# Reordering small TensorE products in the first mixing of a fused two-block kernel

## The edit

Three things move. First, the four small decay products and the four products that spread a row over the partitions stood together ahead of kva; now the spread stands between kva's two blocks and the decay behind them, in another bank, and VectorE copies the decay columns later, ahead of g1's first block. Second, modulation part 3 was summed between the first mLSTM product with the state and the second attention product; it is now summed behind wo1, with VectorE's use of it, and the filler there goes from 18 to 13. Third, the last products, copies and splits of attention and mLSTM stand in another order.

```diff
--- before.py
+++ after.py
@@ -412,12 +412,14 @@
 
 
         def part_place(d):
-            return {0: (0, 0), 1: (1, 0), 2: (2, 0), 3: (4, 0), 4: (6, 0), 5: (4, 0), 6: (4, 6), 7: (4, 7),
+            return {0: (0, 0), 1: (1, 0), 2: (2, 0), 3: (2 * (place["wo0"][0] % 2), 0), 4: (6, 0), 5: (4, 0), 6: (4, 6), 7: (4, 7),
                     8: (2, 8), 9: (2, 9), 10: (6, 0), 11: (4, 0)}[d]
 
 
         TURNED = (0, 1, 4, 5, 0, 1)
 
+
+        PART_ORDER = (0, 1, 2, 4, 3, 5, 6, 7, 8, 9, 10, 11)
 
         def part_acc(d):
 
@@ -803,13 +805,12 @@
                                          bias=st[:, 168 + n:169 + n], scale=st[:, 112 + n:113 + n])
                 ins.then_inc(sem("hstd_ready"), 1)
 
-            normalise(0)
+            take_intra(1, 4)
             for i in range(MT):
                 act.wait_ge(sem("ya_turned"), i + 1)
                 act.activation(yah[:, :, i * P:(i + 1) * P], bank[2 + i][:, :].rearrange("p (i n) -> p i n", i=4),
                                ACT.Copy).then_inc(sem("yah_ready"), 1)
-                if i == 0:
-                    take_intra(1, 4)
+            normalise(0)
             split("bm0", slice(0, 1))
             normalise(1)
             split("bm0", slice(1, 2))
@@ -1093,7 +1094,8 @@
             def collect_part(d, gpost=None):
 
                 i, c0 = PARTS[d]
-                dve.wait_ge(sem("piece_done"), d + 1)
+                n = PART_ORDER.index(d) + 1
+                dve.wait_ge(sem("piece_done"), n)
                 at, _ = part_place(d)
                 if d in GATES:
                     for h in range(2):
@@ -1109,7 +1111,7 @@
                     t = slice(c0 // P, c0 // P + 8)
                     ins = TT(modT[:, i, t], bank[at][:, 0:8], bmod[:, i, t], ALU.add)
                 ins.then_inc(sem("piece_used"), 1)
-                dve.wait_ge(sem("piece_used"), d + 1)
+                dve.wait_ge(sem("piece_used"), n)
 
             def gains(u, g, k0=0, k1=8, b=None):
 
@@ -1293,7 +1295,6 @@
 
             dve.wait_ge(sem("cols_turned"), 1)
             step(dve.tensor_copy(st[:, 64:96], bank[7][:, 0:32]))
-            step(dve.tensor_copy(st[:, 96:112], bank[7][:, 32:48]))
 
             for h2 in range(2):
                 dve.wait_ge(sem("bm_spread"), h2 + 1)
@@ -1303,6 +1304,8 @@
                             C("chunk_t").unsqueeze(1).to_broadcast([P, MT, P]), ALU.add))
             dve.nop().then_inc(sem("arg_ready"), 1)
             prepare("kva", slice(5, 6))
+            dve.wait_ge(sem("decay_spread"), 1)
+            step(dve.tensor_copy(st[:, 96:112], bank[6][:, 32:48]))
             prepare("g1", slice(0, 1))
             dve.wait_ge(sem("cossin_ready"), 1)
             dve.wait_ge(sem("qa_out"), 1)
@@ -1437,22 +1440,23 @@
                 TT(ym[:, m, :].rearrange("p (h n) -> p h n", h=HM), intra[:, m, :, 0:128],
                    osig[:, m, :].rearrange("p (h n) -> p h n", h=HM), ALU.mult).then_inc(sem("ym_ready"), 1)
 
+            def split_ya(m):
+                t = slice(m * P, (m + 1) * P)
+                dve.wait_ge(sem("yah_ready"), m + 1)
+                TT(yal[:, :, t], bank[2 + m][:, :].rearrange("p (i n) -> p i n", i=4),
+                   yah[:, :, t].bitcast(fp), ALU.subtract).then_inc(sem("ya_split"), 1)
+
             take_inter(0)
-            collect_part(3)
-            prepare("ba1", slice(0, 1))
             divided(0)
             head_stats(0)
             head_var(0)
             divided(1)
+            split_ya(0)
+            prepare("ba1", slice(0, 1))
+            split_ya(1)
             head_shift(0)
+            take_inter(1)
             prepare("ba1", slice(1, 2))
-            gains(1, v1T[:, v1["g_pre_ffn"][0]:v1["g_pre_ffn"][1]])
-            for m in range(MT):
-                t = slice(m * P, (m + 1) * P)
-                dve.wait_ge(sem("yah_ready"), m + 1)
-                TT(yal[:, :, t], bank[2 + m][:, :].rearrange("p (i n) -> p i n", i=4),
-                   yah[:, :, t].bitcast(fp), ALU.subtract).then_inc(sem("ya_split"), 1)
-            take_inter(1)
             head_stats(1)
             head_var(1)
             weigh_y(0)
@@ -1538,13 +1542,17 @@
                     dve.nop().then_inc(sem(f"pair{place['wo1'][0] % 2}_free"), 1)
                 add_rows(m)
                 dve.nop().then_inc(sem("x_added"), 1)
-                prepare("ff0", slice(m, m + 1))
+                if m:
+                    collect_part(3)
+                    gains(1, v1T[:, v1["g_pre_ffn"][0]:v1["g_pre_ffn"][1]])
+                else:
+                    prepare("ff0", slice(0, 1))
                 dve.wait_ge(sem("x_std"), m + 1)
                 step(dve.reciprocal(st[:, 4 + m:5 + m], st[:, 4 + m:5 + m]))
                 TS(xn[:, m * D:(m + 1) * D], xt[:, m, :], st[:, 4 + m:5 + m], None, ALU.mult)\
                     .then_inc(sem("xn_ready"), 1)
-            prepare("ff0", slice(2, 3))
-            scale_h(1)
+            prepare("ff0", slice(1, 2))
+            scale_h(1, first_half=lambda: prepare("ff0", slice(2, 3)))
 
             for at, name in ((0, "mu_shift_2"), (15, "k_a_2")):
                 a, z = v2[name]
@@ -2117,18 +2125,23 @@
             pe.wait_ge(sem("rows_exp"), 4)
             for m in range(MT):
                 for q, r in enumerate((0, 4, 5, 6)):
-                    tr(bank[7][:, 16 * m + 4 * q:16 * m + 4 * q + 4], rows[0:4, r, m * P:(m + 1) * P], ident[0:4, 0:4])
+                    last = tr(bank[7][:, 16 * m + 4 * q:16 * m + 4 * q + 4], rows[0:4, r, m * P:(m + 1) * P],
+                              ident[0:4, 0:4])
+            last.then_inc(sem("cols_turned"), 1)
+
+            def spread_rows():
+                for h2 in range(2):
+                    for h in range(2):
+                        last = mm(bank[4 + h2][:, 256 * h:256 * h + 256],
+                                  ident[0:4, 2 * h2 + h:2 * h2 + h + 1].to_broadcast([4, P]), rows[0:4, 7, :],
+                                  start=True, stop=True)
+                    last.then_inc(sem("bm_spread"), 1)
+
+            tokens_out("kva", 256, modulated, inside={0: spread_rows})
             for h in range(HM):
-                last = mm(bank[7][:, 32 + 4 * h:36 + 4 * h], ident[0:4, h:h + 1].to_broadcast([4, P]), rows[0:4, 2, 16:20],
+                last = mm(bank[6][:, 32 + 4 * h:36 + 4 * h], ident[0:4, h:h + 1].to_broadcast([4, P]), rows[0:4, 2, 16:20],
                           start=True, stop=True)
-            last.then_inc(sem("cols_turned"), 1)
-
-            for h2 in range(2):
-                for h in range(2):
-                    last = mm(bank[4 + h2][:, 256 * h:256 * h + 256], ident[0:4, 2 * h2 + h:2 * h2 + h + 1].to_broadcast([4, P]),
-                              rows[0:4, 7, :], start=True, stop=True)
-                last.then_inc(sem("bm_spread"), 1)
-            tokens_out("kva", 256, modulated)
+            last.then_inc(sem("decay_spread"), 1)
             features_out("g1", four, modulated)
 
 
@@ -2263,7 +2276,7 @@
 
             pe.wait_ge(sem("state_ready"), 6)
             inter_part(0)
-            part(3)
+            intra_part(1, 4)
             for h in range(HQ):
                 g = h // 4
                 for kb in range(2):
@@ -2278,10 +2291,8 @@
 
             pe.wait_ge(sem(f"pair{place['g3'][0] % 2}_free"), place["g3"][0] // 2 + 1)
             turn_ya(0)
-            pe.wait_ge(sem("piece_used"), 4)
-            intra_part(1, 4)
+            inter_part(1)
             turn_ya(1)
-            inter_part(1)
             pe.wait_ge(sem("ya_split"), 2)
             features_out("ba0", four, (yah, yal))
 
@@ -2301,7 +2312,9 @@
             tokens_out("wo0", 512, merged, by_halves=True)
             part(4)
             rows_out("wo1", merged)
-            turn_h(1, lambda m: xn[:, m * D:(m + 1) * D], "xn_ready", 2, 18, 2 * (place["wo1"][0] % 2))
+            pe.wait_ge(sem(f"pair{place['wo0'][0] % 2}_free"), place["wo0"][0] // 2 + 1)
+            part(3)
+            turn_h(1, lambda m: xn[:, m * D:(m + 1) * D], "xn_ready", 2, 13, 2 * (place["wo1"][0] % 2))
 
             def feed_forward(letter, down, n):
                 names = ITEMS
```

## The program it belongs to

```python
mod = c @ w_ada + b_ada                     # 6 x 1024, the "modulation"
shift_m, scale_m, gate_m, shift_f, scale_f, gate_f = split(mod, 6)
h = rms_norm(x, g_pre_mix) * (1 + scale_m) + shift_m
q_a, k_a, v_a, q_m, k_m, v_m, o_m, i_m, f_m, g_a, g_m = split(h @ w_in)
y_a = sliding_window_attention(rope(q_a), rope(k_a), v_a, sinks)   # 8 heads of 64
h_m = mlstm_chunkwise(silu(conv(q_m)), silu(conv(k_m)), v_m, i_m, f_m)
#     4 heads of 128, chunks of 64; the state of a chunk:
#     C_new = decay * C + (k * exp(a - m_new)).T @ v
y_m = sigmoid(o_m) * head_layer_norm(h_m)
merged = sigmoid(g_a) * (y_a @ w_branch_attn) + sigmoid(g_m) * (y_m @ w_branch_mlstm)
x = x + gate_m * rms_norm(merged @ w_out, g_post_mix)
h2 = rms_norm(x, g_pre_ffn) * (1 + scale_f) + shift_f              # part 3 is scale_f
x = x + gate_f * rms_norm(ffn(h2), g_post_ffn)
```

## The kernel as it stood

| | |
|---|---|
| time, median of 3 runs | 828.69 us (827.52 to 829.55) |
| span of the profiled execution | 825.2 us |
| TensorE busy (PE) | 777.9 us, 94% |
| VectorE busy (DVE) | 639.3 us, 77% |
| ScalarE busy (ACT) | 393.9 us, 48% |
| GpSimd busy (POOL) | 29.1 us, 4% |
| the chain that ended last | PE 70%, DVE 18%, ACT 4%, DMA 3%, issue 3% |

### Its profile

How to read it: one execution, slowest core, us unless ns; L and a number is a source line. 1 busy time by engine, 2 the same in 40 slices (tenths; PEclk the granted TensorE clock), 3 DMA queues, 4 the chain that set the end, 5 groups by cost and what they waited for, 6 DMA issues and landing times.

```text
span 825.2 us, 15925 instructions
## 1 busy us (share of the span) xinstructions
PE 777.9 (94%) x6642; PEld 711.1 (86%) x6642; DVE 639.3 (77%) x840; ACT 393.9 (48%) x552; POOL 29.1 (4%) x44
## 2 busy tenths in 40 slices
PE   2979999999998999999999999989998999999996
PEld 2878988999878999999887997889967999999874
DVE  5858988887985888867886899887588778555456
ACT  3447754584455354444334786533134545444440
POOL 0200000000001000000000200031010000000000
PEclk9999989997999999999999999999999999999998
DMA  9795677582575999889883843510344679666631
GB/s 358 248 347 168 189 236 251 187 294 82 177 232 157 337 322 333 290 278 328 305 312 126 260 125 117 182 51 4 104 162 145 208 225 347 198 197 187 198 101 51
DMA packets 96021, 173.68 MB, mean 210 GB/s; under 512 B 7767, under 2 KB 55230, under 8 KB 95950
## 3 DMA queue, kind: packets, MB, share of 16 engines
q1 hardware_dynamic: 92848, 165.87, 60.7%
q0 software_dynamic: 1872, 5.86, 2.3%
q10 hardware_dynamic: 1230, 0.95, 0.3%
HBM read 171.60 MB, written 1.05 MB: 209 GB/s over the span
## 4 chain that ended last, share of the span: by engine, by line
PE 70%; DVE 18%; ACT 4%; DMA 3%; issue 3%; ACTq 1%; DVEq 0%; SPq 0%; POOL 0%; POOLq 0%
PE bank L2057 13%; PE bank L2059 12%; PE bank L2058 12%; PE bank L2320 4%; PE bank L2322 4%; PE bank L2321 4%; DVE wlo L446 3%; PE bank L2032 2%; PE bank L2034 2%; PE bank L2033 2%; DVE acc L473 2%; PE bank L2475 1%; PE bank L1988 1%; DMA raw<-in_w_in 1%; DVE arena L473 1%
## 5 line engine op out<-in xcount | busy, mean ns | idle before, releaser
L623 ACT ACTIVATE whi<-raw 128x1024 fp32r<-128x1024 f32 (+2 forms) x220 | 226.3, 1037 | 248.9 <-PE bank L2059 101.6
L446 DVE TENSOR_TENSOR wlo<-raw,whi 128x1024 fp32r<-128x1024 f32 (+2 forms) x220 | 259.6, 1195 | 86.3 <-ACT whi L623 82.1
L2057 PE MATMUL bank<-hh,whi 128*128 128x256 f32 x1016 | 285.5, 281 | 10.8 <-DVE wlo L446 7.8
L2058 PE MATMUL bank<-hl,whi 128*128 128x256 f32 x1016 | 282.7, 278 | 0.0
L2059 PE MATMUL bank<-hh,wlo 128*128 128x256 f32 x1016 | 282.7, 278 | 0.0
L2057 PEld LDWEIGHTS bank<-hh,whi 128*128 128x128 f32 x1016 | 191.8, 189 | 14.9 <-DVE wlo L446 7.4
L2058 PEld LDWEIGHTS bank<-hl,whi 128*128 128x128 f32 x1016 | 192.1, 189 | 0.5 <-issue 0.5
L2059 PEld LDWEIGHTS bank<-hh,wlo 128*128 128x128 f32 x1016 | 191.9, 189 | 0.0
L473 DVE SCALAR_TENSOR_TENSOR acc<-raw,cc,acc 128x1024 f32<-128x1024 f32 x70 | 89.6, 1280 | 7.4 <-DMA raw<-in_w_ada 4.4
L2320 PE MATMUL bank<-whi,ffh 128*128 128x512 f32 x168 | 66.0, 393 | 1.1 <-DVE wlo L446 1.1
L2322 PE MATMUL bank<-whi,ffl 128*128 128x512 f32 x168 | 65.5, 390 | 0.0
(11 more groups left out here) (443 smaller groups left out, 1057.3 us busy)
## 6 DMA issues: line engine op xcount, KB each, us to landing
raw<-in_w_ada SPq DMA_DIRECT2D x96, 512.0 KB, 5.2
raw<-in_w_in SPq DMA_DIRECT2D x54, 512.0 KB, 4.6
raw<-in_w_ffn_in SPq DMA_DIRECT2D x88, 256.0 KB, 4.1
raw<-in_w_ffn_gate SPq DMA_DIRECT2D x44, 256.0 KB, 4.6
raw<-in_w_ffn_up SPq DMA_DIRECT2D x44, 256.0 KB, 5.6
raw<-in_w_ffn_down SPq DMA_DIRECT2D x22, 512.0 KB, 5.3
raw<-in_w_ffn_out SPq DMA_DIRECT2D x22, 512.0 KB, 4.3
raw<-in_w_out SPq DMA_DIRECT2D x16, 512.0 KB, 5.0
```

The lines of the kernel that those rows point to most:

```text
L446: eng.tensor_tensor(lo[:, 0:nk * width], raw[:, b % RAW, 0:nk * width], hi[:, 0:nk * width].bitcast(fp), ALU.subtract)\
L623: act.activation(weight_place(g)[0][:, 0:nk * width], raw[:, b % RAW, 0:nk * width], ACT.Copy)\
L2057: mm(o, wh[:, k, c], xh[:, kk_, :], start=first, stop=False)
L2058: mm(o, wh[:, k, c], xl[:, kk_, :], start=False, stop=False)
```

## Measured

Change in run time: +0.38%.

| | before | after |
|---|---|---|
| median of 11 runs each | 829.55 us | 832.28 us |
| ratio to before | 1 | 1.0038 (95% interval 1.0021 to 1.0055) |
| span of the profiled execution | 825.2 us | 830.4 us |

The ratio is taken over all runs and is not the quotient of the two medians; it is a loss of 3.2 us (1.7 to 4.6).

What follows compares the result with a forecast made beforehand. The prediction took VectorE, not TensorE, to set the path at kva. From 828.7 us it added 2 lost there and took off 3.5 won at attention and mLSTM: 827.2 us, range 823.5 to 830.5.

Steps and rivals of the forecast that it cites:

- VectorE and not TensorE sets the path at kva: Around kva: the path stays mostly on VectorE from 116.71 us until the transfer at 131.06 us.
- The size of that loss: At kva: VectorE waits for the decay columns until 119.2 us, some 2.5 us later than 116.71; 2 us taken as lost.
- the way to a slower kernel: Kva wait costs its full 2.5 us and more, gain at attention and mLSTM near zero: 831.5 us; chance of slower 0.17.
- the other half of that way: Second stretch, attention and mLSTM: the mLSTM statistics on VectorE hold the gain near zero.
- breaking up the small products keeps the clock at 2.4 GHz: At kva: moving the four-row products apart should keep 2.4 GHz; a block of 24 products takes about 2.6 us.
- The win at attention and mLSTM: Second stretch: part 3 (1.88 us) leaves the path, VectorE can close up about 2.5 us; 3.5 us taken as won.
- quicker products: Attention and mLSTM products behind part 3's old place, at granted 0.56 and 0.53, may be quicker; no separate size given.
- "Nothing lost" behind wo1: Behind wo1: part 3 stands in for filler, its two VectorE steps replace one split (1.2 us); nothing lost.
- the term at kva: Around kva: 2 us taken as lost to VectorE's wait for the decay columns.

## Afterwards

### Why the prediction was wrong

The main cause of the slower time is that VectorE, which sets the path at kva, waits twice for small products that now stand behind kva's blocks: 2.43 us for the spread behind the first block and 3.00 us for the decay columns behind the second; before, it waited 0.30 us. With this part of the change undone and the rest kept, the kernel took 827.17 us against 828.64 us for the kernel before (ratio 0.9985), where the whole change is at 1.0038; with this part alone it took 833.82 us (ratio 1.0088).

- **That VectorE and not TensorE sets the path at kva was right.** The delay at g1's first low half, 4.8 us in the trace, was still there at the attention scores 24 us later (4.6 us; both counted without the 1.34 us that were there ahead of kva). The Trainium skill, Perfetto Trace Analysis, section Optimization Strategy, advises to look, in the stretch of interest, for the gaps on the engine that matters there and for the semaphore that ends them. The trace agrees: the two gaps are on VectorE, and with the copy of the decay columns put later on VectorE, TensorE's order untouched, the kernel was 2.1 us faster than the whole change (829.53 us, ratio 1.0013).
- **The size of that loss was the step that failed.** The prediction worked out 2.5 us and took 2; the trace shows 4.8. It had kva's second block at 2.6 us of full clock and the decay products at 0.9; the trace shows 4.3 (from 116.99 to 121.28 us) and 1.3, which is 2.1 of the 2.3 us that it fell short. Part of this is the clock, which fell inside that block. In the trace with the kva part alone it did not fall there, the block took 3.0 us and the delay was 3.3 us, so the fall is worth about 1.5 us (an estimate from two traces), and 0.8 us were missing even at full clock. The prediction did name this wait, at 2.5 us and more, as the way to a slower kernel; the other half of that way, no win at attention, did not come.
- **That breaking up the small products keeps the clock at 2.4 GHz was wrong in the kernel as changed.** TensorE ran the four-row spread from 115.07 to 117 us, busy for all of it at a granted 1.00, and the clock fell to 0.50 at 118.4 us, inside kva's second block, until 121.2. The products there start 0.21 us apart instead of 0.12. The Trainium skill, TensorE: Matmul & The Clock Gate, section What's actually happening, has two levels, the lower one for an idle or cold engine; the two levels are in the trace, but this fall came with the profile showing TensorE busy, and the measurement decides. The prediction took TensorE to be at the lower level while the small products ran, before the change. They too ran at 1.00: the clock fell between 113 and 114 us (granted 0.58 in that us), in the spread's last part, and the stretch at 0.50 is kva's first block behind them. So with the spread between the blocks the fall moved to the second. It is not the main cause: with VectorE's copy of the decay columns put later the clock fell too (0.61 and 0.64), and yet 2.1 us came back; and with the kva part alone it stayed at 1.00 through both blocks, and the kernel was slower all the same (ratio 1.0088).
- **The win at attention and mLSTM was right in size, 3.5 us, and in part luck.** The prediction took it from part 3's own time and from VectorE closing up its idle time, and held quicker products for possible. Without part 3 ahead of it, the attention stretch ran at a granted 1.00 instead of 0.56, and 4.8 us were won by the start of ba0 (5.92 us behind the kernel before at the attention scores, 1.14 us at ba0). Of the five kernels traced, the two with part 3 in its old place fell to 0.50 in the midst of this stretch, and the three without it stayed at 1.00. The order of the last products moved with part 3 in all three, so which of the two keeps the clock is not shown. TensorE then stood idle for half of the 4.4 us before ba0, 1.67 us of it for VectorE's low half of the attention output, the clock fell to 0.57 for the first 3.8 us of ba0, and 1.3 us went back by the turning of the mLSTM output. Neither the 4.8 nor the 1.3 us was forecast. With the kva part undone, and with the copy put later, ba0 kept 1.00, but the win from the attention scores to the second normalised row half was 3.3 and 3.4 us there, no larger. So this second fall is not shown to have cost anything in the end.
- **"Nothing lost" behind wo1 was wrong by 1.1 us.** VectorE's modulation steps did replace one low half in the wait for the second row half, but a low half of ff0 now stands between the two halves of the scaling of h2. VectorE's timeline before, then after:

```profile
251.64 1.29 DVE L1145 TENSOR_TENSOR hl<-arena,hh 128x512 fp32r<-128x512 f32 x2 [0.38 <-ACT hh L642]
252.85 0.99 DVE L1137 TENSOR_SCALAR arena<-bank,gain,modT 128x256 f32<-128x256 f32 x2
254.21 1.29 DVE L1145 TENSOR_TENSOR hl<-arena,hh 128x512 fp32r<-128x512 f32 x2 [0.38 <-ACT hh L642]
```

```profile
250.73 0.17 DVE L1551 RECIPROCAL st<-st 128x1 f32<-128x1 f32 x1 [0.88 <-ACT st L871]
...
254.11 1.29 DVE L1147 TENSOR_TENSOR hl<-arena,hh 128x512 fp32r<-128x512 f32 x2 [0.38 <-ACT hh L644]
255.32 1.22 DVE L448 TENSOR_TENSOR wlo<-raw,whi 128x1024 fp32r<-128x1024 f32 x1
256.45 0.99 DVE L1139 TENSOR_SCALAR arena<-bank,gain,modT 128x256 f32<-128x256 f32 x2
257.82 1.29 DVE L1147 TENSOR_TENSOR hl<-arena,hh 128x512 fp32r<-128x512 f32 x2 [0.37 <-ACT hh L644]
```

The second pair of low halves of h2 begins 3.7 us behind the first instead of 2.6, and 0.88 us of the wait that once held a weight's low half is idle. This place was not put back by itself. But in all three traces with the new place the two pairs lie 3.71 us apart, and in the two with the old place 2.57 and 2.58.

The sum by the trace is 4.8 at kva, some 0.2 of it found again by the scores, 3.5 won at attention, 1.1 lost behind wo1 and 0.4 of that found again: 1.8 us. The measured loss is 3.2 us (1.7 to 4.6), so the sum lies at the lower end of it. The forecast was a win of 1.5 us: of the 4.7 us between, the term at kva makes 2.8 and the one behind wo1 1.1, and 0.6 came back. The rest is open; the slower products of the second block, told below, may have a share in it.

### What to carry to other kernels

Before small products are moved off one engine's path, look for who reads them: if the reader is the engine that sets the path there, it can wait for most of each block put ahead of them (here 2.4 and 3.0 us, for blocks of 2.9 and 4.3 us). A wait for a result that is needed late belongs late in the reader's order; moved behind the next piece of independent work, the wait for the decay columns vanished without a change on TensorE. And a place in a wait that already held useful work is not free: what is pushed out of it comes up elsewhere on the path.

### What the hardware showed that was not expected

Dense products of the same code at the same granted clock ran at two rates. The second block's feed-forward, 30 us of it, before, after, and with the kva part alone:

```profile
650.00:680.00 30.00, 30.00 (x267) 30.00 (x266) 20.70 (x20) 14.54 (x17) 0.00 (x0) 1.00 0.76 234
```

```profile
653.00:683.00 30.00, 30.00 (x257) 30.00 (x256) 19.86 (x19) 13.89 (x16) 0.00 (x0) 1.00 0.74 226
```

```profile
653.00:683.00 30.00, 30.00 (x257) 30.00 (x257) 19.93 (x19) 13.91 (x16) 0.00 (x0) 1.00 0.73 232
```

That is 267 or 257 products in 30 us with TensorE busy throughout and a granted 1.00; the traces with the kva part undone and with the copy put later have 267. Over the stretch it makes the 2.13 us by which the trace after falls back between 643 and 700 us. Both rates are found within one execution, too: in the trace before, 10 us from 650 us hold 91 products and 10 us from 340 us, in the first block's feed-forward, 87, both with TensorE busy throughout at 1.00. Why is open. Both traces that are slow in this stretch are of kernels with the full wait at kva, while the one with the copy put later has it in part and is quick; whether the slow rate comes with the change or falls where it does by chance is not shown, as each kernel has a single trace. So a difference of 2 us between two single traces is no finding until it lies where the kernels differ.
